# Attention units of one core: the divisor products go behind the value products, and ScalarE's copy of the divisors behind the copies of the prepared queries

## The chip, the cores and the metric

The kernel runs on one core of one Trainium2 chip. The metric is the device time of one execution, in microseconds (us); the kernel before was run three times (2140.54, 2143.35 and 2145.37 us) and its median, 2143.35 us, is what the changed kernel's time is set against.

## What is computed

The reference is two transformer blocks, one after the other, on 512 tokens of width 1024. The first block has two layers; each does attention, an output projection, and a gated feed-forward part. Layer 0 attends within a band of 128 tokens to either side (with a sink term in the divisor), layer 1 attends to everything; in both, four further heads attend to 256 memory rows. The second block has a recurrence (RWKV-7), a latent attention with 8 heads (causal), and a routed mixture of experts. The change is in the softmax attention, which all three places share:

```
s = jnp.einsum('bnqhgd,bnkhd->bnhgqk', qb, kw) * ATTN_SCALE
s = jnp.where(mask, s, -jnp.inf)
m = jnp.max(s, axis=-1, keepdims=True)
p = jnp.exp(s - m)
denom = jnp.sum(p, axis=-1)
...
o = jnp.einsum('bnhgqk,bnkhd->bnqhgd', p, vw)
o = o / den_t[..., None]
```

The product of probabilities and values is taken first, and the division comes last. That order leaves the kernel free to choose when it fetches the divisors.

## The kernel before

All five engines run hand-written programs; the order of work on each engine is the order of the calls in the source, and nothing reorders it. Semaphores tie the engines together.

**A unit** is four heads by 128 queries. Layers 0 and 1 have 16 units each (`n` = 0 to 15): twelve of token heads in three groups `g`, then four of memory heads (`g` = 3). The latent attention, written `l == 2`, has two groups of four units. A unit of layer 1 sees 512 keys (four blocks of 128), one of layer 0 sees 256 or 384, a memory unit sees 256, and a unit of the latent attention 128, 256, 384 or 512. The steps of a unit `u`, with the engine in front:

- TensorE `p_scores`: four score tiles, one for each head, each in a bank of PSUM.
- VectorE `v_maxima` (L785 with a mask, L788 without; then L796 or L791 and L794): the maxima. With a mask the masked scores are moved to SBUF on the way, and so the maximum frees the bank; without one (layer 1 and the memory units) the bank is free after the exponential.
- ScalarE `a_exps` (L806, each followed by a read of its sum): four exponentials, whose sums are the divisors.
- VectorE `v_divide` (L817): the reciprocals of the divisors, a column for each head.
- TensorE `p_turns` (L246): the probabilities are transposed, a bank for each block of 128 keys. ScalarE copies blocks 0 and 2 out (`a_turns`, L855), VectorE blocks 1 and 3 (`v_turns`, L863).
- TensorE `p_values`: the value products, into one bank.
- TensorE `p_divisors`: four products that spread the reciprocals over 64 rows each, in the layout of the output, into one bank. ScalarE copies that bank to the one buffer `RDEN` (`a_divisors`, L844).
- VectorE `v_out` (L888): output bank times `RDEN`, written to the attention output.

Beside the units, VectorE splits the queries and keys of coming units into a high and a low half (`v_prepare`, L919 to L929), TensorE transposes them (`p_prepare`, L246), and ScalarE copies them to `QST` and `KST` (`a_prepare`, L936 and L940). `made_ready` says at which unit: iterations 0, 2, 3, 4, 6, 7 and 8 prepare queries and keys (queries alone from 6 on), and iterations 1 and 4 turn memory keys. Iterations 5 and 9 to 15 prepare nothing. The latent attention prepares nothing either; there the hook `beside` lets ScalarE make high halves of later operands (L411).

**Order on TensorE**, iteration `n`: transposes of unit `n`, divisor products of unit `n`, prepared queries and keys, scores of unit `n + 2`, value products of unit `n`. **On ScalarE**: exponentials of unit `n + 1`, copies of the transposes of `n`, copy of the divisors of `n`, copies of the prepared queries and keys, `beside`. **On VectorE**: reciprocals of `n`, maxima of `n + 1`, output of `n - 1`, copies of the transposes of `n`, preparation.

**Banks.** The eight PSUM banks are dealt in rotation by `bank`, in the order in which TensorE's program asks for them. Whoever asks waits until the last reader of the bank's previous tile is done, so a step that is moved also moves the banks of all that follow.

TensorE's program stands at the head of what follows: the output projection (`p_wo`) waits for the output of the last unit (`v_out`), and everything after it in a layer waits for the projection.

Of the kernel before, what the change touches and what calls it, by code (L numbers as in the profile page):

```python
# [132 lines left out]
def build(nc, I, out, hn_scr, y_scr, x_scr, consts):  # L133
    with ExitStack() as ctx:  # L134
# [86 lines left out]
        def bank(e, key, by, step, of=allb):  # L221

            b = of.ids[of.n % len(of.ids)]
            of.n += 1
            if freed[b] is not None:
                e.wait_ge(*freed[b][0][freed[b][1]])
            freed[b] = (by, step)
            key = key if isinstance(key, tuple) else (key,)
            assert key not in seat or not Mark.counting, key
            seat[key] = b  # L230
            return ps[b]
# [532 lines left out]
        def before(units, n, gap):  # L764
            return units[n - gap] if n >= gap else None
# [63 lines left out]
        def p_divisors(e, u):  # L829


            bk = bank(e, ("r", u["name"]), a_att, ("r", u["name"]))
            rden = AST[u["b"]][3]
            e.wait_ge(*v_att["rden", u["name"]])
            for h in range(4):
                r, m = h % 2, h // 2
                t = mm(e, bk[64 * r:64 * r + 64, m * P:(m + 1) * P], rden[:, h:h + 1].broadcast_to((P, 64)), ident, True, True)
            t.then_inc(*p_att.up("r", u["name"]))

        def a_divisors(e, u, last):  # L840
            if last:
                e.wait_ge(*v_att["o", last])
            e.wait_ge(*p_att["r", u["name"]])
            e.activation(RDEN, held("r", u["name"])[:, 0:256], ACT.Copy).then_inc(*a_att.up("r", u["name"]))  # L844
# [20 lines left out]
        def p_values(e, u):  # L865
            bk = bank(e, ("o", u["name"]), v_att, ("o", u["name"]))
            nk = u["n"] // P
            for k in range(nk):
                if not u["own"]:
                    e.wait_ge(*(v_att if on_vec(k) else a_att)["pt", u["name"], k])  # L870
                    for r in range(2):
                        t = mm(e, bk[64 * r:64 * r + 64, 0:256], u["pv"](0, k), u["pt"][:, k, 256 * r:256 * r + 256],
                               k == 0, k == nk - 1)
            if u["own"]:
                for h in range(4):
                    r, m = h % 2, h // 2
                    for k in range(nk):
                        if h == 0:
                            e.wait_ge(*(v_att if on_vec(k) else a_att)["pt", u["name"], k])
                        t = mm(e, bk[64 * r:64 * r + 64, m * P:(m + 1) * P], u["pv"](h, k),  # L880
                               u["pt"][:, k, (2 * r + m) * P:(2 * r + m + 1) * P], k == 0, k == nk - 1)
            t.then_inc(*p_att.up("pv", u["name"]))
# [67 lines left out]
        def made_ready(e, l, n, prepare, memory):  # L950

            for g, i in prepared_before(n):
                prepare(e, l, g, i)
            if n in MEM_AT:
                memory(e, l, *MEM_AT[n])

        def p_attention(e, l, names):
            us = [unit(*n) for n in names]
            for n in range(2):
                if n and l < 2:  # L960
                    p_unread(e, 8 - l)
                    made_ready(e, l, n, p_prepare, p_mkv_turn)
                p_scores(e, us[n])
            for n, u in enumerate(us):
                p_turns(e, u)
                p_divisors(e, u)
                if n + 2 < len(us):
                    if l < 2:
                        made_ready(e, l, n + 2, p_prepare, p_mkv_turn)
                        if (n + 2) % 4 == 0:  # L970
                            g = (n + 2) // 4
                            e.wait_ge(*a_att["k" if g < 3 else "q", l, g, 3])
                            if g == 3:
                                e.wait_ge(*a_mkv["kms", l, 1, 1])
                    p_scores(e, us[n + 2])
                p_values(e, u)

        def v_attention(e, l, names, beside=lambda n: None):
            us = [unit(*n) for n in names]
# [15 lines left out]
        def a_attention(e, l, names, beside=lambda n: None):  # L995
            us = [unit(*n) for n in names]
            a_exps(e, us[0], None)
            if l < 2:
                made_ready(e, l, 1, a_prepare, a_mkv_turn)
            for n, u in enumerate(us):  # L1000
                if n + 1 < len(us):
                    a_exps(e, us[n + 1], before(names, n + 1, 2))
                a_turns(e, u, before(names, n, 1 if l == 2 else 2))
                a_divisors(e, u, before(names, n, 1))
                if n + 2 < len(us) and l < 2:
                    made_ready(e, l, n + 2, a_prepare, a_mkv_turn)
                beside(n)


# [2281 lines left out]
```

## Time and profile before

| what | value |
|---|---|
| time, median of 3 runs | 2143.35 us (2140.54 to 2145.37) |
| span of the profiled execution, first to last instruction | 2140.0 us |
| TensorE busy in that span | 2012.0 us (94%) |
| VectorE, ScalarE busy | 1117.7 us (52%), 658.6 us (31%) |
| layer 0's attention, 100 to 203 us | TensorE busy 89.71, VectorE 72.88, ScalarE 65.42 of 103.00 us |
| layer 1's attention, 720 to 840 us | TensorE busy 107.92, VectorE 82.88, ScalarE 72.90 of 120.00 us |
| latent attention, 1600 to 1675 us | TensorE busy 67.01, VectorE 49.02, ScalarE 45.47 of 75.00 us |
| copy of the divisors (L844) | 40 times, 384 ns in the median |

The profile is of one execution, whose span lies 3.35 us below the median of the runs. It lists, for each engine, instructions in order of time; a bracket behind an instruction gives how long the engine stood idle before it, and which instruction of another engine ended that. Matmuls overlap, and so the distance from one start to the next says what a group of matmuls takes, not its printed duration.

### The profile page before, as it was taken

Reading aid. Unit: us, or ns where it says so; the run is one execution under the profiler, and the core shown is the slowest. Engines: PE = TensorE matmul, PEld = TensorE weight load, DVE = VectorE, ACT = ScalarE, POOL = GpSimd, SP = SyncE. Lnnn points to the kernel's source line nnn. Section 1 sums busy time; section 2 is a strip of 40 time slices with the busy share of each in tenths; the row PEclk is TensorE's granted clock in tenths of the full one; section 3 lists DMA queues with packets and bytes.
Section 4 is the critical chain, followed back from the end, with each engine's and each line's share of the span. In section 5 each row is a group of like instructions: output and inputs, shape, how many; then the busy total and the mean of one; then the engine's idle time right before and its main releaser. Section 6 shows DMA issues by size and latency. Waiting matters only on the chain. (4 is left out here: it accounts for less than half of the span.)

```text
span 2140.0 us, 30374 instructions
## 1 busy us (share of the span) xinstructions
PE 2012.0 (94%) x12684; PEld 1474.1 (69%) x12684; DVE 1117.7 (52%) x2039; ACT 658.6 (31%) x1224; POOL 97.7 (5%) x117
## 2 busy tenths in 40 slices
PE   8989999999999989999999999888998999999777
PEld 4766788888865666788888877767656788854333
DVE  5377745446344676745355466556446655532114
ACT  3275323223121465322223234333126422101001
POOL 0000000000000000000000000111000000011102
PEclk9999999999999999999999999999999999999999
DMA  8200246332140300223232241000020134699996
GB/s 292 79 1 1 79 157 233 121 109 88 69 148 0 128 1 1 79 92 105 79 118 79 81 140 65 24 3 3 24 79 21 60 98 163 260 377 423 424 422 249
DMA packets 114827, 266.36 MB, mean 124 GB/s; under 512 B 8931, under 2 KB 71754, under 8 KB 105663
## 3 DMA queue, kind: packets, MB, share of 16 engines
q1 hardware_dynamic: 108638, 250.24, 31.8%
q0 software_dynamic: 5472, 12.02, 1.5%
q8 instruction: 104, 1.70, 0.4%
q10 hardware_dynamic: 576, 2.10, 0.2%
q14 instruction: 37, 0.30, 0.0%
HBM read 258.62 MB, written 26.21 MB: 133 GB/s over the span
## 5 line engine op out<-in xcount | busy, mean ns | idle before, releaser
L236 PE MATMUL ps<-arena 64*64 64x64 f32 (+11 forms) x6484 | 769.3, 332 | 75.7 <-DMA arena<-in_moe_w_gu 19.1
L236 PEld LDWEIGHTS ps<-arena 64*64 64x64 f32 (+3 forms) x6484 | 439.8, 148 | 369.5 <-issue 268.3
L404 DVE TENSOR_SCALAR arena<-arena 128x1024 int32<-128x1024 int32 (+1 forms) x225 | 150.3, 668 | 121.1 <-PE ps L242 83.8
L246 PE MATMUL ps<-arena 128*128 128x128 f32 (+3 forms) x1182 | 159.9, 280 | 34.4 <-DVE arena L926 11.6
L246 PEld LDWEIGHTS ps<-arena 128*128 128x128 f32 (+3 forms) x1182 | 133.0, 149 | 80.3 <-issue 36.0
L240 PE MATMUL ps<-HTr,WH1r 128*128 128x512 f32 (+1 forms) x448 | 169.3, 378 | 2.4 <-ACT WH1r L411 1.2
L240 PE MATMUL ps<-HTr,WH0r 128*128 128x512 f32 (+1 forms) x448 | 169.2, 378 | 1.2 <-ACT T16r L1119 1.2
L411 ACT ACTIVATE WH0r<-arena 128x1024 fp32r<-128x1024 f32 x86 | 91.4, 1063 | 192.1 <-DVE slot2r L407 84.2
L242 PE MATMUL ps<-T16r,WH1r 128*128 128x512 f32 (+1 forms) x384 | 144.0, 375 | 0.0
L242 PE MATMUL ps<-T16r,WH0r 128*128 128x512 f32 (+1 forms) x384 | 144.0, 375 | 0.0
L411 ACT ACTIVATE WH1r<-arena 128x1024 fp32r<-128x1024 f32 x82 | 87.1, 1064 | 181.3 <-DVE slot0r L407 96.7
L241 PE MATMUL ps<-T16r,slot0r 128*128 128x512 f32 (+1 forms) x288 | 106.5, 370 | 0.0
L358 POOL TENSOR_TENSOR arena<-arena 128x1 f32<-128x1 f32 x54 | 32.3, 598 | 1604.6 <-DVE arena L1072 1159.3
L1274 DVE SCALAR_TENSOR_TENSOR arena<-arena,ps 128x512 f32<-128x512 f32 x44 | 30.2, 687 | 144.0 <-ACT arena L1292 143.8
L240 PEld LDWEIGHTS ps<-HTr,WH1r 128*128 128x128 f32 x448 | 84.3, 188 | 20.1 <-ACT WH1r L411 1.7
L240 PEld LDWEIGHTS ps<-HTr,WH0r 128*128 128x128 f32 x448 | 84.3, 188 | 18.5 <-ACT T16r L1119 1.4
L241 PE MATMUL ps<-T16r,slot2r 128*128 128x512 f32 (+1 forms) x256 | 93.9, 367 | 0.0
L241 PE MATMUL ps<-T16r,slot1r 128*128 128x512 f32 x224 | 88.6, 395 | 0.0
L1278 DVE SCALAR_TENSOR_TENSOR arena<-arena,ps 128x512 f32<-128x512 f32 x44 | 30.3, 688 | 99.5 <-PE ps L242 99.0
L242 PEld LDWEIGHTS ps<-T16r,WH0r 128*128 128x128 f32 x384 | 72.2, 188 | 13.7
L242 PEld LDWEIGHTS ps<-T16r,WH1r 128*128 128x128 f32 x384 | 72.2, 188 | 13.7
L2885 DVE SCALAR_TENSOR_TENSOR arena<-arena,ps 128x256 f32<-128x256 f32 x16 | 6.7, 421 | 133.5 <-ACT arena L2878 133.5
(615 smaller groups left out, 3146.7 us busy)
## 6 DMA issues: line engine op xcount, KB each, us to landing
arena<-in_moe_w_gu SPq DMA_DIRECT2D x28, 2048.0 KB, 27.1
arena<-in_w_gate_up SPq DMA_DIRECT2D x44, 1024.0 KB, 7.4
arena<-in_moe_w_down SPq DMA_DIRECT2D x32, 1024.0 KB, 29.3
arena<-in_w_down SPq DMA_DIRECT2D x8, 2048.0 KB, 7.8
arena<-in_w_in SPq DMA_DIRECT2D x7, 2048.0 KB, 8.1
arena<-in_w_in SPq DMA_DIRECT2D x9, 1024.0 KB, 5.5
arena<-in_w_o SPq DMA_DIRECT2D x4, 2048.0 KB, 7.9
arena<-in_moe_w_gu SPq DMA_DIRECT2D x8, 1024.0 KB, 32.6
```

The lines of the kernel that those rows point to most:

```text
L236: return e.matmul(o, l, r, start=start, stop=stop, skip_group_check=True)
L240: e.matmul(o, l[0], r[1], start=start, stop=False, skip_group_check=True)
L241: e.matmul(o, l[1], r[0], start=False, stop=False, skip_group_check=True)
L242: return e.matmul(o, l[0], r[0], start=False, stop=stop, skip_group_check=True)
L246: return e.transpose(o, i, ident[0:n, 0:n])
L358: e.tensor_tensor(rs, ms, nhalf[:, 0:1], ALU.pow).then_inc(*g_pow.up(*name))
L404: e.tensor_scalar(h.bitcast(I32), raw.bitcast(I32), -4096, None, ALU.bitwise_and).then_inc(*v_half.up(*name, "mask"))
L411: e.activation(view(hi[1]), view(hi[0]), ACT.Copy).then_inc(*a_half.up(*name))
L1274: e.scalar_tensor_tensor(TMPG[q], TMPG[q], 1.0, held("gu", l, c, q, 0), ALU.add, ALU.mult).then_inc(*v_gu.up("t1", l, c, q))
L1278: e.scalar_tensor_tensor(FT(2 * c + q), TMPG[q], 0.5, held("gu", l, c, q, 1), ALU.mult, ALU.mult).then_inc(*v_gu.up("t2", l, c, q))
L2885: e.scalar_tensor_tensor(th, th, 1.0, bk[:, 0:256], ALU.add, ALU.mult).then_inc(*v_mo.up("silu", n))
```

## The change

Two calls move; no instruction is added or dropped. On TensorE, `p_divisors` goes from behind the transposes to behind the value products of the same unit, and so behind the prepared queries and the scores of unit `n + 2`. On ScalarE, `a_divisors` goes behind the copies of the prepared queries and keys. In the latent attention, and in iterations that prepare nothing, ScalarE's order stays as it is, though the bank that it copies is now filled later.

```diff
             for n, u in enumerate(us):
                 p_turns(e, u)
-                p_divisors(e, u)
                 if n + 2 < len(us):
                     if l < 2:
                         made_ready(e, l, n + 2, p_prepare, p_mkv_turn)
...
                     p_scores(e, us[n + 2])
                 p_values(e, u)
+                p_divisors(e, u)
...
                 if n + 1 < len(us):
                     a_exps(e, us[n + 1], before(names, n + 1, 2))
                 a_turns(e, u, before(names, n, 1 if l == 2 else 2))
-                a_divisors(e, u, before(names, n, 1))
                 if n + 2 < len(us) and l < 2:
                     made_ready(e, l, n + 2, a_prepare, a_mkv_turn)
+                a_divisors(e, u, before(names, n, 1))
                 beside(n)
```

TensorE in layer 1, iteration 2 and the first transposes of iteration 3, before. L246 are transposes, four to a bank (`128x128 x4`) or two for the keys (`x2`); `KST,QST` are scores, `64x256` value products, `64x128 x4` divisor products, and `ps` with its number is the bank.

```order
L236 MATMUL ps7<-arena 64x128 x4
L246 MATMUL ps0<-arena 128x128 x4
L246 MATMUL ps1<-arena 128x128 x2
L236 MATMUL ps2<-KST_63,QST_62 128x512 x2
L236 MATMUL ps3<-KST_63,QST_62 128x512 x2
L236 MATMUL ps4<-KST_63,QST_62 128x512 x2
L236 MATMUL ps5<-KST_63,QST_62 128x512 x2
L236 MATMUL ps6<-arena 64x256 x8
L246 MATMUL ps7<-arena 128x128 x4
L246 MATMUL ps0<-arena 128x128 x4
L246 MATMUL ps1<-arena 128x128 x4
L246 MATMUL ps2<-arena 128x128 x4
```

The same place, changed:

```order
L246 MATMUL ps7<-arena 128x128 x4
L246 MATMUL ps0<-arena 128x128 x2
L236 MATMUL ps1<-KST_63,QST_62 128x512 x2
L236 MATMUL ps2<-KST_63,QST_62 128x512 x2
L236 MATMUL ps3<-KST_63,QST_62 128x512 x2
L236 MATMUL ps4<-KST_63,QST_62 128x512 x2
L236 MATMUL ps5<-arena 64x256 x8
L236 MATMUL ps6<-arena 64x128 x4
L246 MATMUL ps7<-arena 128x128 x4
L246 MATMUL ps0<-arena 128x128 x4
L246 MATMUL ps1<-arena 128x128 x4
L246 MATMUL ps2<-arena 128x128 x4
```

The divisor products (`ps7` before) have gone from the top to between the value products and the next transposes, into `ps6`. The third and fourth transposes of the next unit (the last two rows) were dealt `ps1` and `ps2`, the banks of the prepared keys and of the first score tile; now they are dealt the banks of the first and the second score tile.

ScalarE in layer 1, iteration 2 and the first step of iteration 3, before. L806 are the exponentials, L855 the copies of the transposes, L844 the copy of the divisors, L936 and L940 the copies of the prepared query and key.

```order
L806 ACTIVATE arena<-ps,arena 128x512 x4
L855 ACTIVATE arena<-ps 128x512 x2
L844 ACTIVATE arena<-ps 128x256
L936 ACTIVATE QST<-ps 128x4x128
L940 ACTIVATE KST<-ps 128x2x128
L806 ACTIVATE arena<-ps,arena 128x512 x4
```

The same place, changed:

```order
L806 ACTIVATE arena<-ps,arena 128x512 x4
L855 ACTIVATE arena<-ps 128x512 x2
L936 ACTIVATE QST<-ps 128x4x128
L940 ACTIVATE KST<-ps 128x2x128
L844 ACTIVATE arena<-ps 128x256
L806 ACTIVATE arena<-ps,arena 128x512 x4
```

The copy of the divisors is now the last step ahead of the next exponentials.

TensorE in layer 1, memory units (`KMS` are their scores; `64x128` are both divisor products, `x4`, and value products, `x8`), before:

```order
L246 MATMUL ps<-arena 128x128 x8
L236 MATMUL ps<-arena 64x128 x4
L236 MATMUL ps<-KMS,QST 128x256 x8
L236 MATMUL ps<-arena 64x128 x8
L246 MATMUL ps<-arena 128x128 x8
```

The same place, changed:

```order
L246 MATMUL ps<-arena 128x128 x8
L236 MATMUL ps<-KMS,QST 128x256 x8
L236 MATMUL ps<-arena 64x128 x12
L246 MATMUL ps<-arena 128x128 x8
L236 MATMUL ps<-arena 64x128 x12
```

Value and divisor products of one unit now follow each other (`x12`), and the next transposes come behind both.

## Rows read from the trace of the kernel before

**Rows 1.** Timeline, TensorE, layer 1, one iteration: start, duration, instruction, idle before.

```profile
746.98 1.97 PE L246 MATMUL ps<-arena 128*128 128x128 f32 x16
748.88 0.66 PE L236 MATMUL ps<-arena 128*64 128x128 f32 x8
750.48 0.87 PE L246 MATMUL ps<-arena 128*128 128x128 f32 x6 [0.95 <-DVE arena L926]
751.11 2.10 PE L236 MATMUL ps<-KST,QST 128*128 128x512 f32 x8
753.13 1.95 PE L236 MATMUL ps<-arena 128*64 128x256 f32 x16
755.01 1.97 PE L246 MATMUL ps<-arena 128*128 128x128 f32 x16
```

**Rows 2.** Timeline, VectorE, the same iteration.

```profile
748.18 1.50 DVE L863 COPY arena<-ps 128x512 f32<-128x512 f32 x2 [0.66 <-PE ps L246]
...
750.25 0.22 DVE L926 TENSOR_SCALAR arena<-arena 128x128 int32<-128x128 int32 x1
```

**Rows 3.** Timeline, ScalarE, the iteration after it.

```profile
754.70 0.69 ACT L806 ACTIVATE arena<-ps,arena 128x512 f32<-128x512 f32 x1 [2.63 <-DVE arena L796]
...
757.37 1.09 ACT L855 ACTIVATE arena<-ps 128x512 f32<-128x512 f32 x2
```

**Rows 4.** Timeline, TensorE, layer 1, one iteration that prepares nothing.

```profile
805.49 0.66 PE L236 MATMUL ps<-arena 128*64 128x128 f32 x8
806.07 2.11 PE L236 MATMUL ps<-KST,QST 128*128 128x512 f32 x8
```

**Rows 5.** Timeline, TensorE, layer 0, one iteration that prepares.

```profile
158.44 0.63 PE L246 MATMUL ps<-arena 128*128 128x128 f32 x4 [1.02 <-DVE arena L815]
```

**Rows 6.** Timeline, TensorE, layer 1, memory units and the end of the layer's attention.

```profile
817.99 1.22 PE L236 MATMUL ps<-KMS,QST 128*128 128x256 f32 x8
...
824.85 1.09 PE L246 MATMUL ps<-arena 128*128 128x128 f32 x8
828.68 1.09 PE L246 MATMUL ps<-arena 128*128 128x128 f32 x8
...
831.35 1.12 PE L236 MATMUL ps<-arena 128*64 128x128 f32 x16 [0.99 <-ACT arena L855]
...
835.95 6.28 PE L236 MATMUL ps<-arena 128*128 128x512 f32 x14 [0.52 <-DVE arena L888]
```

**Rows 7.** Timeline, ScalarE, layer 1, memory units.

```profile
818.16 0.38 ACT L844 ACTIVATE arena<-ps 128x256 f32<-128x256 f32 x1 [0.46 <-PE ps L236]
...
824.95 0.47 ACT L806 ACTIVATE arena<-ps,arena 128x256 f32<-128x256 f32 x1 [1.77 <-PE ps L236]
...
826.76 0.61 ACT L855 ACTIVATE arena<-ps 128x512 f32<-128x512 f32 x1
```

**Rows 8.** Timeline, TensorE, latent attention, first group.

```profile
1630.27 1.53 PE L246 MATMUL ps<-arena 128*128 128x128 f32 x12
1631.73 0.66 PE L236 MATMUL ps<-arena 128*64 128x128 f32 x8
1634.23 1.92 PE L236 MATMUL ps<-arena 128*64 128x128 f32 x24 [1.85 <-ACT arena L855]
```

**Rows 9.** Timeline, ScalarE, latent attention, first group.

```profile
1628.34 0.62 ACT L411 ACTIVATE YH01r<-arena 128x512 fp32r<-128x512 f32 x1
1630.67 0.72 ACT L806 ACTIVATE arena<-arena 128x512 f32<-128x512 f32 x1 [1.72 <-DVE arena L796]
```

**Rows 10.** Waits, 1600 to 1675 us: engine, line, waited for, total us, times, longest.

```profile
PEld ps L236 <- DVE arena L817: 6.2, 4, 2.1
```

**Rows 11.** Timeline, TensorE, among the experts.

```profile
2002.33 9.64 PE L236 MATMUL ps<-arena 128*64 128x512 f32 x32 [4.18 <-DMA arena<-in_moe_w_gu]
```

**Rows 12.** Windows: length, busy us of five engines, granted clock (third number from the end).

```profile
2004.00:2006.00 2.00, 2.00 (x8) 0.76 (x6) 0.00 (x0) 0.00 (x0) 0.00 (x0) 0.50 1.03 428
1632.00:1636.00 4.00, 2.15 (x32) 1.84 (x28) 1.45 (x4) 3.35 (x10) 0.00 (x0) 1.00 0.00 0
```

## The prediction

> **What bounds the kernel now.** I read the table of time and stages first: TensorE is the busiest engine everywhere, and in the three attention stretches nine tenths of it are busy, so a gain can come only from its gaps there. Then I read the timelines of the three engines side by side, one iteration of each kind, and asked of each gap on TensorE which instruction ended it.
>
> In layer 1 an iteration that prepares takes 8.03 us [rows 1]: transposes 1.90, divisor products, a gap, prepared query and key, scores 2.02, value products 1.88. The gap of 0.95 us is ended by VectorE's L926, the last mask of the preparation. VectorE got there by waiting 0.66 us for the transposes, copying them for 1.50 us, and splitting [rows 2]. So the loop is: transposes, VectorE's copies and splits, prepared transposes, scores, values, next transposes. The divisor products lie inside VectorE's part of that loop; they cost nothing, since TensorE waits there anyway. In layer 0 the same gap is 1.02 us [rows 5]. In an iteration that prepares nothing the scores follow the divisor products without idle time, 0.58 us from start to start [rows 4]: there TensorE is full. In the memory units it is full as well: 3.83 us from one unit's transposes to the next [rows 6]. ScalarE has slack in both: 2.63 us idle before the exponentials in layer 1 [rows 3], 1.77 us in a memory unit [rows 7].
>
> **What is removed.** Nothing but a place in the order. A gain would need the divisor products to wait now. They don't: the 0.66 us printed for the eight records [rows 1, 4, 8] is the same in every kind of iteration, with no idle time in front of them in these rows. The 0.58 us (0.6 below) is thus their price wherever nothing hides them, and the change takes them out of the gap that hid them.
>
> **What is added, part by part.** T is the start of the transposes of unit n + 1, which come directly behind the moved products of unit n.
>
> *The moved products.* Wherever TensorE waited behind them, the wait's end stays (it hangs on VectorE, which hangs on the transposes), and the products are paid for after the values: +0.6 per iteration. In layer 0 that is all for the eight iterations with preparation or memory keys (0 to 4 and 6 to 8): 8 x 0.6 = 4.7 us. Layer 0's maxima free the score banks early, and the exponentials are not what its transposes wait for.
>
> *ScalarE's copy.* It now waits for products that wait for the values, and the next exponentials are queued behind it, for VectorE's maxima are done earlier. ScalarE takes a finished bank 0.17 us after TensorE's next start (817.99 to 818.16), and copies for 0.38 [rows 6, 7], so the exponentials of unit n + 2 cannot start before about T + 0.5. In layer 1 they now start at T - 0.3 (754.70 against 755.01) [rows 1, 3]. This closes a new loop: exponentials, copies of transposes, values, divisor products, copy, next exponentials.
>
> *Memory units, by that loop.* Exponentials from T + 0.5, 1.81 us until the copy of the transposes can start [rows 7], 0.61 for that copy, 0.1 to hand over: values at T + 3.0. They take 1.1 [rows 6], the products 0.6: next transposes at T + 4.65 against T + 3.83, +0.8. Iterations 12 to 14 of each layer: 2.5 us each time. Layer 0's iteration 11 pays it too (+0.8); 10, where the exponentials are longer but TensorE's own work also, +0.65; 5 and 9, where values wait for ScalarE already, +0.35 each. Together layer 0: 2.5 + 0.8 + 0.65 + 0.7 = 4.65.
>
> *Layer 1, the banks.* There a score bank is free only after its exponential, and the third and fourth transposes are now dealt the banks of the first and second score tile. First exponential done at T + 0.5 + 0.7, the second 0.67 later (2.67 for four, 754.70 to 757.37 [rows 3]). The third transposes, due at T + 0.95, start at about T + 1.3, the fourth at T + 2.0 instead of T + 1.4: +0.55. VectorE's second copy, its splits and all behind them shift by as much, which with the products gives +1.15 for each of seven preparing iterations (1 to 4, 6 to 8), 8.05; iteration 0 pays 0.6 alone, since its first exponentials are ahead. Iterations 5 and 9: the third and fourth exponential (T + 2.6, T + 3.3) hold the scores too; TensorE was full, so the moved products cost nothing there, but the two bank waits give +0.9 each. Iteration 10, with scores of half the width, +1.1; 11, whose exponentials are short, +0.15. With the memory units: 8.05 + 0.6 + 1.8 + 1.1 + 0.15 + 2.5 = 14.2.
>
> *The end of a layer.* The projection waits for the last output (835.95) [rows 6]. That output must now wait for products (0.6), copy (0.4) and two hand-overs behind the last values: +1.1, in each of two layers.
>
> *Latent attention.* ScalarE's `beside` copy of 0.62 us [rows 9] stands behind the divisors' copy, and the exponentials behind both. They start 0.4 after the transposes now (1630.67 against 1630.27) [rows 8, 9]; changed, they start at T + 0.2 + 0.3 + 0.6 = T + 1.1 or a little sooner, where T itself is 0.6 late: +1.1. The values of unit 2 wait for the copies behind them (1.85 us [rows 8]), so TensorE is +1.1 there, +1.7 with the products, and the last unit adds 0.6: +2.3 a group. The second group's side copy is wider, which I leave to the range. Two groups: 4.6.
>
> **The sum.** Layer 0: 4.7 + 4.65 + 1.1 = 10.5. Layer 1: 14.2 + 1.1 = 15.3. Latent: 4.6. Together +30.4 us on a span of 2140.0. What follows each stretch hangs on its end, and I find nothing that would swallow the delay. The profiled span lies 3.35 below the median of the runs; the difference is carried over, so the time is 2143.35 + 30.4 = 2174 us.
>
> Two prices are not shown by any row, the bank wait and the copy's wait at its new place. Below, both are zero if the exponentials turn out to have room; then only the products' own time remains: 22 iterations with cover today (11 in layer 0, 9 in layer 1, 2 in the latent part) x 0.6 + 2.2 for the two ends = 15 us. Above, a bank wait one exponential longer (0.67) in ten iterations of layer 1 gives +6.7, 37 us; the wide side copy +1 to +2 more. I take the middle path because each hand-over in it is a row.
>
> **Rivals.**
>
> *Only the products move* (2143.35 + 15 = 2158). For it: ScalarE is idle for 1.8 to 2.6 us before the exponentials today. Against: most of that idle time is spent before the maxima are ready, and the copy comes after them.
>
> *The wait for the reciprocals is the bound, and goes: faster.* The waits of the latent stretch name L817 for TensorE's loads, 6.2 us in four waits [rows 10]. Were these the divisor products, they would no longer hold scores and values: 2143.35 - 6.2 = 2137. It decides if the first instruction after such a gap is a divisor product. Against: the gap of 1.85 us stands before the 24 records of the value products; the eight records of the divisors ran before it, without waiting, and the row names the copy of the transposes [rows 8]. VectorE's reciprocal was merely the last to signal.
>
> *Nothing changes.* Every delay would have to end in a wait that exists anyway. For it: VectorE waits too. Against: it waits 0.66 us for the very transposes that are delayed [rows 2]. 2143.
>
> *The clock falls.* After 4.18 us without a matmul TensorE ran at a granted 0.50, 1.2 GHz [rows 11, 12]; after gaps up to 1.85 us in the attention it kept 1.00, 2.4 GHz [rows 12]. In the latent attention the changed gap before the values of unit 2 is 1.85 + 0.6 + 0.55 = 3.0 us, between the two. If it falls there in both groups, the 4 us or so of matmuls behind it take twice as long: +8, 2182. The Trainium skill ("TensorE: Matmul & The Clock Gate", Part 1) says that the throttled clock is the default and that activity releases it; by that rule longer gaps can cost more than their length, as the 0.50 of the rows shows too, while the rows leave open whether 3 us are enough.
>
> **How the numbers follow.** Forecast 0.77, only the products 0.10, clock 0.05, faster 0.05, no change 0.03. The range goes from the products-only price, 2158, to the sum with longer bank waits or the clock's fall, 2184. What it leaves out is mainly the last two cases and the tails. Faster by over 0.2% (about what a measurement of this kernel can tell from no change) 0.05, within 0.2% 0.03, slower 0.92.
>
> **What the changed profile would show.** The divisors' copy L844 with an idle time before it in nearly all 40 places, released by TensorE, where the exponentials now have theirs. In a preparing iteration of layer 1 about 9.2 us from transposes to transposes, and a break within the sixteen transposes ended by L806. In the memory units about 4.65 us, values waiting for L855. In layer 0's preparing iterations the gap before L246 grown from 1.0 to 1.6 us, and nothing else. VectorE's L888 at the end of each layer about 1.1 us behind the last values. I am wrong if the exponentials still start before the divisors' copy could be done, if the preparing iterations of layer 0 grow by clearly more or less than 0.6, or if the transposes of layer 1 run unbroken.

## The result and the profile after

The changed kernel takes 2175.6 us in the median of four runs (2174.48 to 2178.68), against 2143.62 for the kernel before beside it: a ratio of 1.0151, 95% interval 1.0138 to 1.0163. The forecast was 2174.0, with a range from 2158 to 2184. The profiled execution is the longest of the four, 2178.68 us with a span of 2176.5.

| what | before | after |
|---|---|---|
| span of the profiled execution | 2140.0 us | 2176.5 us |
| TensorE busy in it | 2012.0 us | 2027.7 us |
| layer 0, first scores to projection | 90.98 us | 100.86 us |
| layer 1, the same | 114.00 us | 132.49 us |
| latent, both groups (32 transposes of group 0 to the matmul behind it all) | 63.22 us | 69.61 us |
| mean granted TensorE clock | 0.993 | 0.987 |

The three stretches grew by 9.9, 18.5 and 6.4 us, 34.8 of the 36.5 us. Between them nothing moved: layer 0's projection to layer 1's first scores is 525.56 us before and 525.51 after. Another 1.4 us lie behind the latent attention.

TensorE in layer 1, one iteration that prepares, after (timeline: start, duration, instruction, idle before and what ended it); it answers to [rows 1]:

```profile
772.46 1.09 PE L246 MATMUL ps<-arena 128*128 128x128 f32 x8
773.74 1.32 PE L246 MATMUL ps<-arena 128*128 128x128 f32 x8 [0.19 <-ACT arena L806]
776.60 0.87 PE L246 MATMUL ps<-arena 128*128 128x128 f32 x6 [1.53 <-DVE arena L926]
777.23 2.09 PE L236 MATMUL ps<-KST,QST 128*128 128x512 f32 x8
779.25 2.38 PE L236 MATMUL ps<-arena 128*64 128x256 f32 x24
781.56 1.09 PE L246 MATMUL ps<-arena 128*128 128x128 f32 x8
```

The iteration takes 9.10 us instead of 8.03. The sixteen transposes, one row before, are broken in two by an exponential: their third bank is held by a score tile. The gap ahead of the prepared transposes is 1.53 instead of 0.95, by the 0.58 us of the products that stood there. The products are the last eight of the 24 records behind the scores.

ScalarE in the same iteration and in a memory unit of layer 0, after; it answers to [rows 3] and [rows 7]:

```profile
772.63 0.39 ACT L844 ACTIVATE arena<-ps 128x256 f32<-128x256 f32 x1 [4.67 <-PE ps L236]
772.91 0.68 ACT L806 ACTIVATE arena<-ps,arena 128x512 f32<-128x512 f32 x1
...
187.18 0.38 ACT L844 ACTIVATE arena<-ps 128x256 f32<-128x256 f32 x1 [1.76 <-PE ps L236]
187.46 0.47 ACT L806 ACTIVATE arena<-ps,arena 128x256 f32<-128x256 f32 x1
...
189.26 0.61 ACT L855 ACTIVATE arena<-ps 128x512 f32<-128x512 f32 x1
```

ScalarE's idle time now stands before the divisors' copy, ended by the products, and the first exponential starts behind that copy: 0.45 us after T in layer 1 (T is 772.46 there), 0.44 in the memory unit (T is 187.02). Over the whole program, what most of its 40 copies waited for (the line's own view: us, times):

```profile
its engine sat idle before it (us, times) until:
  PE ps L236: 92.4, 35
```

TensorE in layer 0's memory units and at the layer's end, after; it answers to [rows 6]:

```profile
187.02 1.10 PE L246 MATMUL ps<-arena 128*128 128x128 f32 x8
...
190.02 1.55 PE L236 MATMUL ps<-arena 128*64 128x128 f32 x24
191.51 1.09 PE L246 MATMUL ps<-arena 128*128 128x128 f32 x8
...
198.99 2.59 PE L236 MATMUL ps<-arena 128*64 128x128 f32 x24 [1.91 <-ACT arena L855]
...
206.62 14.00 PE L236 MATMUL ps<-arena 128*128 128x512 f32 x32 [1.06 <-DVE arena L888]
```

A unit takes 4.49 us instead of 3.83 [rows 6], and the projection waits 1.06 us for L888 instead of 0.52. The rows also show what the forecast did not have here: the same 24 products take 1.55 us at 190.02 and 2.59 at 198.99, behind a gap of 1.91 us.

That is the granted clock, 0.66 in the window from 198 to 202 us. TensorE in the latent attention, after, with the window behind the first gap (third number from the end: granted clock); the 32 records are the 24 of the value products and the 8 of the divisors. It answers to [rows 8]:

```profile
1663.60 3.85 PE L236 MATMUL ps<-arena 128*64 128x128 f32 x32 [2.98 <-ACT arena L855]
1696.89 3.66 PE L236 MATMUL ps<-arena 128*64 128x128 f32 x32 [3.40 <-ACT arena L855]
```

```profile
1664.00:1668.00 4.00, 4.00 (x38) 3.83 (x37) 0.00 (x0) 0.46 (x2) 0.00 (x0) 0.62 0.00 0
```

In the first three iterations of layer 1 it falls as well. Timeline and a window, after:

```profile
743.59 0.87 PE L246 MATMUL ps<-arena 128*128 128x128 f32 x6 [1.58 <-DVE arena L926]
...
745.34 3.66 PE L236 MATMUL ps<-KST,QST 128*128 128x512 f32 x8
```

```profile
746.00:748.00 2.00, 2.00 (x7) 1.52 (x6) 1.33 (x2) 0.91 (x3) 0.00 (x0) 0.50 0.00 0
```

Eight score products that take 2.09 us at 777.23 take 3.66 here, at 1.2 GHz.

### The profile page after: what moved, and what is told of

Same layout as the page of the kernel before. It is cut to its first block and busy times, and to the rows that moved or that the text cites. A ratio compares the mean times of both kernels' runs of the same rounds, so it can differ in the third digit from the quotient of the medians.

```text
span 2176.5 us, 30374 instructions
## 1 busy us (share of the span) xinstructions
PE 2027.7 (93%) x12684; PEld 1487.2 (68%) x12684; DVE 1119.2 (51%) x2039; ACT 658.5 (30%) x1224; POOL 97.7 (4%) x117
## 5 line engine op out<-in xcount | busy, mean ns | idle before, releaser
L236 PE MATMUL ps<-arena 64*64 64x64 f32 (+10 forms) x6484 | 768.1, 334 | 82.9 <-DMA arena<-in_moe_w_gu 18.0
L236 PEld LDWEIGHTS ps<-arena 64*64 64x64 f32 (+3 forms) x6484 | 447.6, 150 | 375.5 <-issue 266.3
L246 PE MATMUL ps<-arena 128*128 128x128 f32 (+3 forms) x1182 | 166.7, 283 | 47.2 <-DVE arena L926 16.8
L246 PEld LDWEIGHTS ps<-arena 128*128 128x128 f32 (+3 forms) x1182 | 134.3, 150 | 93.2 <-issue 33.8
L240 PEld LDWEIGHTS ps<-HTr,WH0r 128*128 128x128 f32 x448 | 84.3, 188 | 18.5 <-ACT T16r L1119 1.4
L242 PEld LDWEIGHTS ps<-T16r,WH1r 128*128 128x128 f32 x384 | 72.2, 188 | 13.7
L242 PEld LDWEIGHTS ps<-T16r,WH0r 128*128 128x128 f32 x384 | 72.1, 188 | 13.7
L407 DVE TENSOR_TENSOR slot2r<-arena 128x1024 fp32r<-128x1024 f32 x61 | 74.7, 1225 | 2.1
```

The costliest lines, as they stand in the source:

```text
L236: return e.matmul(o, l, r, start=start, stop=stop, skip_group_check=True)
L240: e.matmul(o, l[0], r[1], start=start, stop=False, skip_group_check=True)
L242: return e.matmul(o, l[0], r[0], start=False, stop=stop, skip_group_check=True)
L246: return e.transpose(o, i, ident[0:n, 0:n])
L407: e.tensor_tensor(view(lo[1]), raw, h, ALU.subtract).then_inc(*v_half.up(*name))
```

## Experiments

Each ratio is against runs of the kernel before on the same chip. "Layer 0" and "layer 1" below are the lengths from first scores to projection, as in the table.

**Parts of the change.** The moves are made in one of the three stretches alone; in `p_attention`, and likewise for `a_divisors`:

```diff
                 p_turns(e, u)
+                if not (l == 0):
+                    p_divisors(e, u)
...
                 p_values(e, u)
-                p_divisors(e, u)
+                if l == 0:
+                    p_divisors(e, u)
```

> Both moves (products behind the values, ScalarE's copy behind the prepared queries) in layer 0 alone; layer 1 and the latent attention keep the old order. Theory of the forecast: eight preparing or memory-key iterations pay the products' own time and no more, the memory units pay the loop over ScalarE's copy, the layer's end 1.1: +10.5 against the kernel before (+9.7 by the starts of the transposes in the traces of before and after), so about 2153. Rival, only the products' time counts: +6. Rival, the loss is not local but comes from the clock over the whole program: clearly more than 10, with a granted clock below 1.00 outside layer 0.

> Both moves in layer 1 alone. Theory of the forecast: +15.3 (score banks held by later exponentials, products uncovered). By the starts of the transposes in the trace of after +18.5, of which about 5 us lie in three iterations where the granted clock fell; where the clock stays at 1.00 in the first iterations it should be nearer to 13 or 14, where it falls 18 to 19. Rival, only the products' time counts: +6.5. So about 2157 to 2162.

> Both moves in the latent attention alone. Theory of the forecast: +4.6; by the trace of after +6.4, with the gap ahead of the values of unit 2 at 3.0 and 3.4 us and a fallen clock behind it. So +5 to +6.5, about 2149. If the three parts of the change are independent, the differences of the three kernels add up to that of the whole change, 32 us; a sum well below it says that delays of one part let another part's cost appear, well above that something swallows delay.

Measured: layer 0 alone 2154.3 us, ratio 1.0049 (1.0032 to 1.0065), +10.5; layer 1 alone 2159.86, 1.0076 (1.006 to 1.0093), +16.3; latent alone 2149.56, 1.0026 (1.0016 to 1.0035), +5.6. The sum, 32.4, is the whole change's 1.0151. So the loss is local to each stretch, and nothing later swallows it. The price of the products alone (6 and 6.5 in two layers) is excluded. That layer 0 alone measures the forecast's 10.5 is luck: the granted clock fell in that profile too (0.93 in the window from 106 to 130 us, 0.95 from 130 to 165), and layer 0 is 101.68 us long; where the clock stayed at 1.00 it is 99.20, 8.2 more than before. The other two contain falls as well (0.96 in layer 1; in the latent part the value products of the first group, below).

**ScalarE's order alone.** The products stay, the copy moves:

```diff
                 a_turns(e, u, before(names, n, 1 if l == 2 else 2))
-                a_divisors(e, u, before(names, n, 1))
                 if n + 2 < len(us) and l < 2:
                     made_ready(e, l, n + 2, a_prepare, a_mkv_turn)
+                a_divisors(e, u, before(names, n, 1))
```

> The products stay behind the transposes; only ScalarE copies the divisors behind the prepared queries and keys. Theory of the forecast: the loss comes from the products' place, by which ScalarE's copy waits for them and delays the exponentials; with the products at their old place the copy finds them done, and its new place shifts the prepared copies ahead by 0.4 us: between -3 and +2. Rival, ScalarE's order is itself the cause, since the prepared copies come last in the loop and the divisors' bank is held longer: +10 or more.

Measured 2145.89 us, ratio 1.0011 (1.0001 to 1.0021): +2.4 us, a little above the upper end of what I gave; layers 0 and 1 grow by 0.9 us each. The copy waits for the products 2.3 us in all, at 5 places, as before the change, and TensorE waits for it 0.5 us at most (score banks of iteration 0). ScalarE's order by itself is nearly free; it is the products' place that makes its copy late. The latent part, where this kernel does what the kernel before does, is 64.85 us in the profile instead of 63.22, for there the clock fell behind the same gap as in [rows 8]. TensorE in the latent attention, ScalarE's order alone:

```profile
1637.11 3.20 PE L236 MATMUL ps<-arena 128*64 128x128 f32 x24 [1.85 <-ACT arena L855]
```

The reverse, the products moved and ScalarE's order kept, is what the change is in the latent attention (+5.6). In the layers it was not tried: in iteration 0 the value products are dealt the bank of the first prepared query, and TensorE would wait for a copy that is queued behind the copy of divisors that TensorE has yet to compute.

**How much the gap hides.** On the kernel before, in the old place, the four products are issued twice into the same bank:

```diff
-            for h in range(4):
+            for h in (0, 1, 2, 3, 0, 1, 2, 3):
                 r, m = h % 2, h // 2
```

> The kernel before with the divisor products issued twice into the same bank, in the old place: 0.6 us more of TensorE in each of 40 units, with no change of order. Theory of the forecast (the gap of about 1 us behind them hides them in the preparing iterations): only the units without a gap pay, layer 0 four or five, layer 1 six, latent up to six, and the layers' last units nothing: 6 to 9 us above the kernel before, 2150 to 2153, and the starts of transposes in layer 0's iterations 3, 4, 7 and 8 as far apart as before. Rival, the products are paid for everywhere: 40 times 0.58, 23 us, 2166.

Measured 2148.41 us, ratio 1.0015 (1.0006 to 1.0025): +3.2 by the ratio, +4.1 by the medians, below my 6 to 9. TensorE in layer 0, one iteration that prepares and the start of the next, with the products twice:

```profile
131.71 1.09 PE L246 MATMUL ps<-arena 128*128 128x128 f32 x8
132.73 1.09 PE L236 MATMUL ps<-arena 128*64 128x128 f32 x16
134.40 0.87 PE L246 MATMUL ps<-arena 128*128 128x128 f32 x6 [0.58 <-DVE arena L926]
...
137.63 1.09 PE L246 MATMUL ps<-arena 128*128 128x128 f32 x8
```

The second set lengthens the products from 0.66 to 1.09 us, shortens the gap from 1.02 to 0.58, and the iteration takes 5.92 us where it took 5.93 (130.79 to 136.72 in the trace of before). Here the cover is seen directly. In the memory units a second set costs 0.43 to 0.44 (183.28 to 187.54, 4.26 us, against 3.83). Two errors made my figure too high: a set behind products of its own kind costs 0.43, not the 0.58 of a set behind transposes, and in layer 0 waits for L855 cover part of the rest.

**The bank wait.** The changed kernel, but `bank` is called for the divisors ahead of the scores; the products are still issued last:

```diff
                         made_ready(e, l, n + 2, p_prepare, p_mkv_turn)
+                    p_divisor_bank(e, u)
...
                     p_scores(e, us[n + 2])
                 p_values(e, u)
                 p_divisors(e, u)
```

> The changed kernel, but the divisor products' bank is dealt its place in the rotation behind the prepared query and key and ahead of the scores; the products are still issued behind the values. The third transposes then get the bank of the divisors, copied by about T + 0.6, and only the fourth one gets that of the first score tile, as in the kernel before. Theory of the forecast (in layer 1 the third and fourth transposes wait for score banks held by exponentials, 0.55 per iteration): the break within the sixteen transposes goes, VectorE's second copy comes earlier by half a microsecond, and some ten iterations of layer 1 gain 0.4 to 0.55 each: 4 to 6 us less than the changed kernel, about 2170, and more if the clock then holds in its first iterations. Layer 0 and the latent attention as in the changed kernel. Rival, the break is only a symptom and the next wait ends last anyway: within 1 us of the changed kernel, 2175.

Measured 2169.87 us, ratio 1.0126 (1.0108 to 1.0143), 5.4 us better than the changed kernel by the ratios. TensorE in layer 1, one iteration, with the bank dealt early:

```profile
765.49 1.97 PE L246 MATMUL ps<-arena 128*128 128x128 f32 x16
769.00 0.87 PE L246 MATMUL ps<-arena 128*128 128x128 f32 x6 [1.53 <-DVE arena L929]
...
773.97 1.97 PE L246 MATMUL ps<-arena 128*128 128x128 f32 x16
```

The sixteen transposes are whole again (L929 is the old L926, three lines further down), and the iteration takes 8.48 us, 0.45 more than before the change: that is the products. The other 0.62 of the 1.07 was the bank. Iterations 5 and 9 are not cured: 7.2 us against 6.40 before, as in the changed kernel, for there the scores wait for L806 too (0.74 us). In this profile the clock in layer 1 stayed at 1.00, so that the layer is 123.38 us, 9.1 less than in the profile of the changed kernel; not all of that is the bank.

**ScalarE's copy doubled.** The changed kernel, with the copy of the divisors made twice:

```diff
+            e.activation(RDEN, held("r", u["name"])[:, 0:256], ACT.Copy).then_inc(*a_att.up("r0", u["name"]))
+            e.wait_ge(*a_att["r0", u["name"]])
             e.activation(RDEN, held("r", u["name"])[:, 0:256], ACT.Copy).then_inc(*a_att.up("r", u["name"]))
```

> The changed kernel with the divisors' copy on ScalarE made twice, one after the other, which adds about 0.4 us and a hand-over (say 0.5 together) to ScalarE at that place. Theory of the forecast (a closed loop over ScalarE's copy sets the memory units and, by the score banks, layer 1, while layer 0's preparing iterations wait for VectorE alone): memory units +0.5 each, layer 1's iterations 1 to 9 up to +0.5 each, latent group up to +0.5 to +1, the two ends +0.5 each; the eight preparing iterations of layer 0 unchanged. Sum 8 to 12 us more than the changed kernel, 2184 to 2188. Rival, TensorE is simply full and ScalarE has room: the ends alone, +1.

Measured 2194.37 us, ratio 1.0228 (1.0205 to 1.0251): 16.5 us above the changed kernel by the ratios, more than my 8 to 12. TensorE in layer 0's memory units and in layer 1, with two copies:

```profile
191.30 1.09 PE L246 MATMUL ps<-arena 128*128 128x128 f32 x8
196.20 1.09 PE L246 MATMUL ps<-arena 128*128 128x128 f32 x8
...
767.77 1.09 PE L246 MATMUL ps<-arena 128*128 128x128 f32 x8
769.46 1.32 PE L246 MATMUL ps<-arena 128*128 128x128 f32 x8 [0.60 <-ACT arena L806]
...
777.29 1.10 PE L246 MATMUL ps<-arena 128*128 128x128 f32 x8
```

A memory unit takes 4.90 us, +0.41; a preparing iteration of layer 1 9.52, +0.42, and the break before the third transposes grows from 0.19 to 0.60. Both loops over ScalarE's copy are closed, as the forecast had it: 0.4 us more on ScalarE is 0.4 us more on TensorE. I missed two things. Layer 0's preparing iterations, which I had called independent of ScalarE, grow by 0.2 each (134.09 to 140.64, 6.55 us against 6.37): the output product L888 waits for the copy and stands ahead of VectorE's own copies, and it had only 0.1 us to spare. And layer 1, 142.92 us, holds five iterations with slow scores (3.1 to 3.6 us) instead of three.

**The clock.** The changed kernel with unread matmuls in the gaps, and then the same together with the early bank:

```diff
                 p_turns(e, u)
+                if l == 1 and n + 2 < len(us) and prepared_before(n + 2):
+                    p_unread(e, 4)
...
+                if l == 2 and n % 4 == 2:
+                    p_unread(e, 7)
+                if l < 2 and n == 14:
+                    p_unread(e, 3)
                 p_values(e, u)
```

> The changed kernel with matmuls whose result nobody reads put into the gaps behind which the granted clock fell: four ahead of each prepared query of layer 1, three ahead of the last but one unit's values in layers 0 and 1, seven ahead of the values of each latent group's third unit (about 0.25 us each, all inside the wait). Theory (gaps of 1.6 to 3.4 us made longer by the change let the clock fall to 0.50, and that is why layer 1 cost 18.5 instead of 15): the clock stays at 1.00 in the attention, iterations 0 to 2 of layer 1 drop by about 5 us together, the ends and the latent units by 2 to 3: 5 to 9 us less than the changed kernel, about 2168. Rival, the falls of the clock have another cause than the idle time, or the added matmuls come into the way of the splits' followers: no gain, or slower.

> The changed kernel with both the divisor bank dealt ahead of the scores (2169.9 alone) and the unread matmuls in the gaps (2171.8 alone). If the bank wait and the falls of the clock are two separate terms, the gains of 5.5 and 5 add: about 2165. If the earlier bank gained mainly because it shortened the gaps that let the clock fall, 2168 to 2170.

Measured with the unread matmuls alone 2171.76 us, ratio 1.0127 (1.0108 to 1.0147); with both 2167.5, 1.0102 (1.0085 to 1.0119). By the ratios the two gains, 0.0024 and 0.0025, add to within the intervals, though the median of 2167.5 lies between the two times I had given. The unread matmuls, timeline of the first:

```profile
743.06 1.16 PE L236 MATMUL ps<-arena 128*128 128x128 f32 x8 [0.46 <-ACT arena L806]
...
745.95 2.09 PE L236 MATMUL ps<-KST,QST 128*128 128x512 f32 x8
...
1659.91 2.35 PE L236 MATMUL ps<-arena 128*64 128x128 f32 x32 [1.42 <-ACT arena L855]
```

The scores at the head of layer 1 are back at 2.09 us from 3.66, the latent products at 2.35 from 3.85. Layer 1 is 127.74 us, the latent part 66.52: the falls cost 4.7 and 3.1 us in the profiled execution of the changed kernel. With both edits layer 1 is 123.35, so the bank is worth 4.4 there. In the execution with the unread matmuls alone the clock fell at two places in layer 0 instead, where the two kernels are alike (0.94 in the window from 100 to 130 us, 0.95 from 130 to 165), and layer 0 is 1.0 longer than in the profile of the changed kernel: the two profiles differ by 7.1 us. The 5 us of the ratios are less, since the profile of the changed kernel is its slowest execution.

The Trainium skill ("TensorE: Matmul & The Clock Gate", Part 1) has it that the throttled clock is the default and that activity releases it. These two runs agree as far as they go: in both profiles the clock is 1.00 in layer 1 and in the latent part, with matmuls of no use in the waits. That these matmuls were needed for it is not shown for layer 1, where the early bank alone kept 1.00 as well.

**Taking the cover away.** The kernel before, with VectorE's splits ahead of its copies of the transposes; then the moves of the change on top:

```diff
-                v_turns(e, u, before(names, n, 1 if l == 2 else 2))
                 if n + 2 < len(us) and l < 2:
                     made_ready(e, l, n + 2, v_prepare, v_mkv_split)
+                v_turns(e, u, before(names, n, 1 if l == 2 else 2))
```

> The kernel before, with one change of another kind: VectorE prepares and splits the next query and key ahead of its copies of the transposes instead of behind them. Theory of the forecast (in a preparing iteration the loop is transposes, VectorE's copies, its splits, the prepared transposes; TensorE's gap of about 1 us, which hid the divisor products, ends with the last split): the splits move into VectorE's wait for the transposes and the gap goes, up to 0.9 us in each of some 15 preparing iterations, less what the later copies of the transposes then hold up: 4 to 14 us faster than before, 2129 to 2139. Rival, the copies of the transposes come later by the splits' length and hold the values: no change or slower.

Measured 2128.73 us, ratio 0.9933 (0.9915 to 0.995): 14.4 us faster than the kernel before, the best of all. TensorE in layer 1, one iteration:

```profile
748.28 1.97 PE L246 MATMUL ps<-arena 128*128 128x128 f32 x16
750.18 0.66 PE L236 MATMUL ps<-arena 128*64 128x128 f32 x8
750.77 0.87 PE L246 MATMUL ps<-arena 128*128 128x128 f32 x6
...
755.30 1.97 PE L246 MATMUL ps<-arena 128*128 128x128 f32 x16
```

The iteration is [rows 1] without its gap: 7.02 us instead of 8.03. The gap was VectorE's order. Layer 0 loses 5.9 us, layer 1 8.1.

> Both moves of the change on top of the kernel in which VectorE splits the next query and key ahead of its copies (2128.7). There the gap that hid the divisor products is gone, so they cost 0.58 where they stand and 0.44 behind the values. Theory of the forecast (the products were hidden in that gap, and moving them out of it is what costs): in layer 0's preparing iterations the moves then cost nothing, the 0.44 each of the plain change is missing; what stays is ScalarE's loop in the memory units, the layer ends, the bank waits of layer 1 and the latent part, 16 to 22 us above 2128.7, so 2145 to 2151, against 32 between the plain kernels. Rival, the moves cost what they cost wherever the gap is: 2161.

Measured 2154.9 us, ratio 1.0051 (1.0034 to 1.0068): 25 to 26 us above 2128.73, between my 16 to 22 and the rival's 32. Layer 0 grows by 8.0 us, layer 1 by 11.6, the latent part by 6.5. The 0.44 of the products was to go in layer 0's preparing iterations; instead iteration 3 takes 5.55 us against 4.82. VectorE there, with the moves and then without, T being 131.20 and 131.10:

```profile
131.87 0.42 DVE L888 TENSOR_TENSOR arena<-ps,arena 128x256 f32<-128x256 f32 x1 [1.18 <-PE ps L246]
132.21 0.28 DVE L919 TENSOR_SCALAR arena<-arena 128x256 int32<-128x256 int32 x1
```

```profile
131.21 0.42 DVE L888 TENSOR_TENSOR arena<-ps,arena 128x256 f32<-128x256 f32 x1 [0.20 <-PE ps L236]
131.55 0.28 DVE L919 TENSOR_SCALAR arena<-arena 128x256 int32<-128x256 int32 x1
```

The first row names the transposes, but L888 needs only the value products and ScalarE's copy, and the copy runs from 131.38 to 131.77. With it the output product comes 0.67 us behind T instead of 0.11, and the splits queue behind it. To see whether that is the whole of the miss, the splits go ahead of the output product as well:

```diff
+                if n + 2 < len(us) and l < 2:
+                    made_ready(e, l, n + 2, v_prepare, v_mkv_split)
                 if n:
                     v_out(e, us[n - 1])
                 v_turns(e, u, before(names, n, 1 if l == 2 else 2))
```

> The moved order with VectorE's splits not only ahead of its copies but also ahead of the output product of the unit before (L888). In the moved order with splits ahead of the copies only (2154.9) that output product starts 0.67 us behind T instead of 0.11, since it waits for ScalarE's copy of the divisors (131.38, done 131.76, output product 131.87), and the splits stand behind it, which left gaps of 0.8 us in layer 0. If that is what my expectation of 2145 to 2151 missed, the gaps of 0.8 us ahead of layer 0's prepared transposes close, its preparing iterations take 4.7 to 4.9 instead of 5.3 to 5.5 us, layer 0 loses 4 to 6 us, layer 1 little: 2148 to 2151. Rival, the gap has another cause (the exponentials or the copies of the transposes): within 2 us of 2154.9.

Measured 2153.3 us, ratio 1.0048 (1.0031 to 1.0065): within 2 us of the run before it. Layer 0 falls by 2.0 us, not 4 to 6. TensorE in layer 0's iterations 1 and 3 (the last row begins iteration 4):

```profile
120.72 1.97 PE L246 MATMUL ps<-arena 128*128 128x128 f32 x16
122.44 1.20 PE L236 MATMUL ps<-KST,QST 128*128 128x256 f32 x8
124.33 1.95 PE L236 MATMUL ps<-arena 128*64 128x256 f32 x20 [0.69 <-ACT arena L855]
...
131.67 1.75 PE L246 MATMUL ps<-arena 128*128 128x128 f32 x14
...
136.37 1.09 PE L246 MATMUL ps<-arena 128*128 128x128 f32 x8
```

Half of the account in my expectation stands. In iterations 3 and 7 the gap closes, the prepared transposes are part of the same row as the others, and they take 4.70 and 4.68 us, as they should (5.55 and 5.31 with the output product first). In iterations 1, 2 and 6 little is won (0.01, 0.05 and 0.15 us): the prepared transposes come without a gap there too, but TensorE then waits for ScalarE's copy L855 (0.69 us before the values of iteration 1, 0.25 in the scores of iteration 2, 0.32 before the values of iteration 6), behind the exponentials that start behind the divisors' copy. That is the loop of the memory units, next in line in these iterations once VectorE's is taken away. In this order a memory unit takes 4.49 us, as in the changed kernel.

## Why the prediction was right, point by point

The time, 2175.6 against 2174.0, agrees better than the working deserves, and that is luck: at a clock of 1.00 the terms of all three stretches were too large, by 5 us together, and the fall of the clock, which I gave a chance of 0.05, came true in part and made up for it. Without falls of the clock (layer 0 of the kernel with the early bank, 99.20 us; layer 1 and the latent part of the kernel with unread matmuls):

| stretch | forecast | measured, clock at 1.00 | profiled execution |
|---|---|---|---|
| layer 0 | 10.5 | 8.2 | 9.9 |
| layer 1 | 15.3 | 13.7 | 18.5 |
| latent | 4.6 | 3.3 | 6.4 |
| sum | 30.4 | 25.2 | 34.8 |

*The moved products.* Right in kind: they were hidden in VectorE's gap, and the gap grew from 1.02 to 1.60 us in layer 0 and from 0.95 to 1.53 in layer 1, by just their time. The size was off. I took 0.58 us, the distance from products to scores [rows 4], for their price everywhere. Behind value products they cost 0.44; the eight iterations of layer 0 grew by 0.43 to 0.47 each, 3.6 us together instead of 4.7.

*ScalarE's loop, memory units.* Exponentials at T + 0.44 (forecast T + 0.5), values at T + 3.0 (forecast the same), next transposes at T + 4.49 (forecast 4.65); what is missing is again the products' 0.15. Doubling the copy showed that the loop is closed.

*Layer 1's banks.* The third transposes start at T + 1.28 (forecast T + 1.3), and dealing the bank earlier gives 0.62 us back per iteration (forecast 0.55). The two errors nearly cancel in the iteration, 1.07 against 1.15. Iterations 5 and 9 grew by 0.8 (forecast 0.9), 10 by 1.0 (1.1), 11 by 0.14 (0.15).

*The ends* cost 1.0 in layer 1 (forecast 1.1).

*Latent.* The exponentials start at T + 0.97 (forecast T + 1.1), and the gap ahead of unit 2's values is 2.98 us (forecast 3.0); in the second group 3.40, with the wider side copy. At a clock of 1.00 the groups grow by 1.45 and 1.85 us instead of 2.3. The step that was too large is "T itself is 0.6 late": in the kernel with unread matmuls the transposes of unit 2 start 11.44 us behind those of unit 0, before 11.35. Unit 0, where a gap hid the products, loses 0.44 (5.47 us to the next transposes instead of 5.03), and unit 1, where nothing hid them, wins 0.35 back (5.97 instead of 6.32).

*The clock.* The rival placed it in the latent gap alone, at +8 us. It came there, for 3.1 us, and also where I had not looked: at the end of layer 0, behind 1.91 us, and in layer 1's first iterations, where the gaps of 1.53 to 1.67 us are shorter than the 1.85 behind which the clock had kept 1.00 [rows 8, 12]. That step failed: I read one gap at 1.00 as a bound on all, and even this gap is no bound, since with ScalarE's order alone the clock fell behind the same 1.85 us. The falls cost some 9.6 us in the profiled execution. Over all executions 32.4 less 25.2, 7 us, are left for them, net of falls that the kernel before has too (mean clock of its executions 0.988 to 0.995); this remainder is a difference, not a measurement of its own.

*The other rivals.* "Only the products move" fell with the break in the transposes and the doubled copy; "faster" with the values, which still wait for L855 and not for L817; "nothing changes" with every stretch.

*What the changed profile would show.* L844 has idle time before it in all 40 places, released by TensorE in 35. Layer 1's iteration is 9.1 us, with the break by L806. In layer 0's preparing iterations the gap is 1.6 us as said, but the iteration grew by 0.44, not 0.6: one of the signs by which I would be wrong, and it concerns the size of the products' price, not the mechanism.

What stays open is where the clock falls in a given execution.

## What to carry to other kernels

Work that costs nothing where it stands has a cover; before moving it, find the instruction that ends the gap, and ask whether the new place has one too. A moved product takes its reader along: here ScalarE's copy became the step ahead of the next exponentials, and the bank rotation handed later tiles to banks that are freed later. And the gap that hid the work was itself the thing to remove: reordering VectorE gave 14 us, where the moved products lost 32.

## What the runs showed of the hardware

- The length of a gap did not decide whether the granted clock fell. In layer 1 the gap of 1.58 us was followed by 0.50 in the changed kernel; with the early bank a gap of 1.59 us at the same place was followed by 1.00. The unchanged latent gap of 1.85 us was followed by 1.00 in the kernel before [rows 12] and by 0.57 (window from 1637 to 1641 us) with ScalarE's order alone.

```profile
742.58 0.87 PE L246 MATMUL ps<-arena 128*128 128x128 f32 x6 [1.59 <-DVE arena L929]
...
744.33 2.09 PE L236 MATMUL ps<-KST,QST 128*128 128x512 f32 x8
```

- In the kernel with the moves in the latent part alone, the 32 records of value and divisor products took 3.61 us behind a gap of 2.98, and 2.36 behind one of 3.41:

```profile
1634.25 3.61 PE L236 MATMUL ps<-arena 128*64 128x128 f32 x32 [2.98 <-ACT arena L855]
...
1667.66 2.36 PE L236 MATMUL ps<-arena 128*64 128x128 f32 x32 [3.41 <-ACT arena L855]
```

- The eight records of the divisor products cost 0.58 us from start to start between transposes and scores [rows 4], but 0.43 to 0.45 behind value products or behind another set of their own.
